# Background weight copies of a macaron block: fourteen early and two later, respaced over the whole first feed-forward

**Trace summary.** How to read it: one execution, slowest core, us unless ns; L and a number is a source line. 1 busy time by engine, 2 the same in 40 slices (tenths; PEclk the granted TensorE clock), 3 DMA queues, 4 the chain that set the end, 5 groups by cost and what they waited for, 6 DMA issues and landing times.

```text
span 1094.2 us, 15935 instructions
## 1 busy us (share of the span) xinstructions
PE 1077.5 (98%) x5862; PEld 902.4 (82%) x5862; DVE 676.3 (62%) x997; ACT 496.4 (45%) x805; POOL 111.3 (10%) x100
## 2 busy tenths in 40 slices
PE   8999999999999999999999999999999999999997
PEld 5788888888878886889778777878999999988876
DVE  3745555555553545886786676669766676573333
ACT  5522223222222224776796676448444544541222
POOL 1000000000000001111111011000000000286340
PEclk9999999999999999999999999999999999999999
DMA  9767888885473652397789677245676676232221
GB/s 345 235 225 275 268 286 288 272 285 173 150 223 104 187 163 58 88 215 161 186 172 206 129 146 164 77 115 141 188 193 173 175 201 185 78 106 97 87 96 77
DMA packets 207720, 191.23 MB, mean 175 GB/s; under 512 B 6588, under 2 KB 182828, under 8 KB 205612
## 3 DMA queue, kind: packets, MB, share of 16 engines
q1 hardware_dynamic: 200064, 146.33, 45.2%
q0 software_dynamic: 7424, 44.04, 16.2%
q10 hardware_dynamic: 172, 0.06, 0.0%
HBM read 186.21 MB, written 44.04 MB: 210 GB/s over the span
## 4 chain that ended last, share of the span: by engine, by line
PE 88%; DVE 5%; ACT 3%; DMA 2%; issue 1%; SPq 0%; DVEq 0%; POOL 0%; ACTq 0%
PE bank L873 27%; PE bank L875 27%; PE bank L874 27%; PE bank L1191 1%; PE bank L893 1%; PE bank L1163 1%; PE bank L1139 1%; PE bank L1140 1%; DMA x_nat<-in_x_dram 1%; ACT w_hi L1344 1%; PE bank L1224 0%; PE bank L919 0%; DMA k_hh_a<-k_hh_a 0%; DVE y L2400 0%; DMA k_hh_b<-k_hh_b 0%
## 5 line engine op out<-in xcount | busy, mean ns | idle before, releaser
L1812 DVE TENSOR_TENSOR w_lo<-w_raw,w_hi 128x1024 fp32r<-128x1024 f32 x99 | 121.2, 1225 | 166.5 <-ACT w_hi L1344 165.9
L873 PE MATMUL bank<-h_hi,w_hi 128*128 128x512 f32 x544 | 222.1, 408 | 0.3 <-DVE h_lo L1892 0.2
L875 PE MATMUL bank<-h_hi,w_lo 128*128 128x512 f32 x544 | 215.4, 396 | 0.0
L874 PE MATMUL bank<-h_lo,w_hi 128*128 128x512 f32 x544 | 215.2, 396 | 0.0
L1344 ACT ACTIVATE w_hi<-w_raw 128x1024 fp32r<-128x1024 f32 x99 | 104.6, 1057 | 205.3 <-PE bank L875 177.1
L873 PEld LDWEIGHTS bank<-h_hi,w_hi 128*128 128x128 f32 x544 | 102.6, 189 | 28.0 <-issue 4.2
L874 PEld LDWEIGHTS bank<-h_lo,w_hi 128*128 128x128 f32 x544 | 102.5, 188 | 26.0 <-issue 2.9
L875 PEld LDWEIGHTS bank<-h_hi,w_lo 128*128 128x128 f32 x544 | 102.4, 188 | 24.7
L1922 DVE TENSOR_TENSOR up_lo<-up_raw,up_hi 128x1024 fp32r<-128x1024 f32 x80 | 86.7, 1085 | 22.3 <-ACT up_hi L1424 22.3
L873 PE MATMUL bank<-combo,up_hi 128*128 128x256 f32 x320 | 90.5, 283 | 0.4 <-DVE kept_u L1929 0.4
L875 PE MATMUL bank<-combo,up_lo 128*128 128x256 f32 x320 | 90.7, 283 | 0.0
(11 more groups left out here) (274 smaller groups left out, 2201.6 us busy)
## 6 DMA issues: line engine op xcount, KB each, us to landing
w_sums<-in_w_ffn_up_dram POOLq DMA_DIRECT2D x24, 1280.0 KB, 8.8
ada_w<-in_w_ada_dram SPq DMA_DIRECT2D x56, 512.0 KB, 3.9
w_raw<-in_w_ffn_up_dram SPq DMA_DIRECT2D x48, 512.0 KB, 6.9
up_raw<-w_sums SPq DMA_DIRECT2D x40, 512.0 KB, 5.4
w_raw<-in_w_in_dram SPq DMA_DIRECT2D x28, 512.0 KB, 4.3
w_sums<-w_sums POOLq DMA_DIRECT2D x8, 1280.0 KB, 10.2
up_raw<-in_w_ffn_up_dram SPq DMA_DIRECT2D x20, 512.0 KB, 4.0
down_raw<-in_w_ffn_down_dram SPq DMA_DIRECT2D x20, 512.0 KB, 3.5
```

Of the source, the lines that this page charges most:

```text
L873: mm(dst, wh, xh, start=start, stop=False, skip_group_check=skip)
L874: mm(dst, wh, xl, start=False, stop=False, skip_group_check=skip)
L875: return mm(dst, wl, xh, start=False, stop=stop, skip_group_check=skip)
L1812: v.tensor_tensor(w_lo[:, s, :], w_raw[:, r, :], w_hi[:, s, :].bitcast(F32), ALU.subtract)\
```

**Old kernel.**

| what | value |
|---|---|
| time, median of 3 runs | 1097.16 us (1095.96 to 1097.3) |
| profiled execution | 1095.96 us, span 1094.2 us |
| TensorE busy (PE) | 1077.5 us, 98% of the span |
| VectorE, ScalarE, GpSimd busy | 676.3 us, 496.4 us, 111.3 us |
| granted TensorE clock | 0.999 of full |
| hardware-queue DMA, software-queue DMA | 146.33 MB, 44.04 MB |
| first and last of the fourteen early copies issued | 59.43 us, 235.99 us |

**Computes.**

```python
def swiglu(h, w_up, w_down):
    gate, up = jnp.split(h @ w_up, 2, axis=-1)
    return (jax.nn.silu(gate) * up) @ w_down

ada = (silu(c) @ w_ada[l] + b_ada[l]).reshape(b, 3, 3, D_MODEL)
shift, scale, gate = ada[:, :, 0], ada[:, :, 1], ada[:, :, 2]
h = modulate(x, g_ffn1[l], shift[:, 0], scale[:, 0])
x = x + 0.5 * gate[:, 0][:, None, :] * swiglu(h, w_ffn1_up[l], w_ffn1_down[l])
h = modulate(x, g_mix[l], shift[:, 1], scale[:, 1])
...   # proj = h @ w_in, two kinds of attention, mix = (...) @ w_out
x = x + gate[:, 1][:, None, :] * mix
h = modulate(x, g_ffn2[l], shift[:, 2], scale[:, 2])
x = x + 0.5 * gate[:, 2][:, None, :] * swiglu(h, w_ffn2_up[l], w_ffn2_down[l])
return rmsnorm(x, g_final)
```

**Modification.** The fourteen copies that GpSimd starts during the first up projection, at `w_used` counts of 4 to 35 in steps of two or three, are issued at counts 6 to 50 in steps of four. The first ten lie in the up projection, the other two in the down projection. All four copies of S4 are issued at counts 54, 57, 60 and 63; two of them were at 32 and 35, and two stood in the mixer behind `repeat_k(1)` and `repeat_k(2)`. Their number, size and sources, and the adding transfers, stay.

```diff
@@ -696,16 +696,16 @@
                 pool.wait_ge(w_used, t)
 
             for r in range(4):
-                copied_after(T_UP1 + 4 + 12 * r // 5)
+                copied_after(T_UP1 + 6 + 4 * r)
                 one_piece(sums_rows(S1, r), pieces_rows(up_a, r), False)
             for r in range(4):
-                copied_after(T_UP1 + 4 + 12 * (r + 4) // 5)
+                copied_after(T_UP1 + 22 + 4 * r)
                 one_piece(sums_rows(S3, r), pieces_rows(gate_a, r), False)
             for r in range(4):
-                copied_after(T_UP1 + 4 + 12 * (r + 8) // 5)
+                copied_after(T_UP1 + 38 + 4 * r)
                 one_piece(sums_rows(S2, r), pieces_rows(gate_a, r), False)
-            for r in range(2):
-                copied_after(T_UP1 + 4 + 12 * (r + 12) // 5)
+            for r in range(4):
+                copied_after(T_DOWN1 + 10 + 3 * r)
                 one_piece(sums_rows(S4, r), pieces_rows(gate_b, r), False)
 
             pool.wait_ge(w_used, T_MIX)
@@ -725,7 +725,6 @@
                 if j in (1, 2):
                     for r in (2 * j - 2, 2 * j - 1):
                         one_piece(sums_rows(S1, r), pieces_rows(up_b, r), True)
-                    one_piece(sums_rows(S4, j + 1), pieces_rows(gate_b, j + 1), False)
                 elif j == 3:
                     for r in range(3):
                         one_piece(sums_rows(S3, r), pieces_rows(up_a, r), True)
```

**Effect.** Run time went up by 0.82%.

The changed kernel took 1105.21 us as a median (1104.71 to 1109.12), against 1097.09 us before (1095.96 to 1097.3): slower by 8.1 us, a ratio of 1.0082 with a 95% interval of 1.0065 to 1.0099. The profiled execution took 1106.69 us with a span of 1104.9 us, which is 10.7 us longer than the span before. Twelve copies, not fourteen, stand at counts 6 to 50; the two of them at 46 and 50 and the four of S4 make six in the down projection.

The account below looks back on a forecast made before the run. The prediction took TensorE to bound the kernel where the change acts. From 1097.16 us it added 0.8 us of new down projection stalls and subtracted 0.2 us for the mixer, giving 1097.8 us, range 1095.8 to 1100.2 us.

Parts of the forecast that it names:

- Thinning the copies in the up projection brings nothing.: Up projection: TensorE is busy for 46.00 of 46 us, so shorter loads there are worth nothing.
- The two copies taken from the mixer bring at most 0.65 us, counted as 0.2.: Mixer window where the two copies stood: TensorE idles 0.65 us, which bounds the gain; 0.2 us counted.
- A copy adds about 2.1 us to a weight load.: Down projection: a 512 KB load takes 6.9 us beside copies, 4.8 us without, so a copy adds about 2.1 us.
- Most of this ends in the lead of two tiles; 0.8 us of stalls remain.: Down projection: a lead of two tiles absorbs most of the load delay, leaving 0.8 us of new stalls.
- Only the copies at counts 46 and 50 meet late loads.: Start of the down projection, where weight loads run late: the 0.8 us of new stalls fall near these two copies.
- The up projection carried 282 GB/s without a stall, so the down projection can carry more than its 210.: Down projection: at most 210 GB/s before the copies, against 282 GB/s in the up projection without a stall.
- The rival named in the prediction, that the late loads find no slack: Down projection: two copies each pass 2.1 us to TensorE, about 1101.4 us; slower by over 0.2% had chance 0.19.

**Why the prediction was wrong.**

The prediction was 1097.8 us, within 0.2% of before; measured were 1105.21 us against 1097.09 us.

The main cause: the six copies put into the first down projection slow weight loads beside them, to 8.45 to 9.48 us on the chain that ended last, and SyncE's queue issues most weight loads there only behind a load of conditioning weights that waits for VectorE, so a slow load delays the load two tiles on. A turn of that ring then takes up to 14.4 us where TensorE needs 9.8 to 11.2 us for two tiles, and TensorE stalls. With all copies left where the change puts them, and only this issue order changed so that the weight loads leave one tile earlier, the kernel took 1097.77 us beside 1098.0 us of the kernel before in the same runs: the whole loss was gone.

Step by step:

- *Thinning the copies in the up projection brings nothing.* Borne out: from 45 to 288 us TensorE waited for no weight part, before or after. But the loads did not get shorter, as it assumed: their median landing rose from 6.9 to 10.1 us. The step of four goes with that, as the other kernel with copies four counts apart had 9.8 us, one with three counts 7.7, and two with the old spacing 7.2 and 7.3; why is open. What is left of the change when the down projection's stalls are gone, 1097.77 us against 1097.14 us for the kernel before with the same issue order, is too small to be told apart.
- *The two copies taken from the mixer bring at most 0.65 us, counted as 0.2.* They brought nothing that shows: the changed kernel was 8.59 us behind at the mixer's 483 us mark and 8.58 us behind at its 613 us mark.
- *A copy adds about 2.1 us to a weight load.* Mis-sized. This was the difference of two medians, 6.9 us in the up projection and 4.8 us in the down projection, and a median mixes loads that meet a copy with loads that do not. Loads on the chain that met one took 9.48, 9.15 and 8.45 us, against 4.65 us for the late load before and 4.95 us for one between two copies: a copy adds 3.5 to 4.8 us. The Trainium skill says on its page "DMA: Bandwidth & Descriptors", in "Issuing engines are not separate DMA queues", that transfers interleave on the same 16 DMA engines whichever engine starts them. The trace agrees: the load that took 9.48 us was SyncE's and the copy beside it GpSimd's, and the DMA engines were busy throughout those 10 us (a share of 1.04), at 354 GB/s.
- *Most of this ends in the lead of two tiles; 0.8 us of stalls remain.* This is the step that failed. The lead was never compared with the whole turn: landing plus 4.3 to 4.9 us for the high part, VectorE's work and the next issue. With 4.95 us of landing the turn is 9.2 us and just fits; with 9.48 us it is 14.4 us and does not. In place of 0.8 us the two halves of the down projection cost 3.93 and 4.00 us, and TensorE waited 7.6 us for low parts instead of 0.7.
- *Only the copies at counts 46 and 50 meet late loads.* Wrong. With only the four copies of S4 moved into the down projection (counts 54 to 63), the second half had 3.5 us of waits and the kernel lost 5.2 us. With only the two copies at 46 and 50 there it lost 2.9 us. The second half has the same ring as the first, and before it was only just fast enough, which a trace without stalls does not show.
- *The up projection carried 282 GB/s without a stall, so the down projection can carry more than its 210.* The argument compared averages over tens of us, which say nothing of a single load: beside one copy the DMA engines had no time to spare for 10 us. Whether that costs anything was decided by the order of the queue. From 305 to 341 us the changed kernel moved 260 GB/s and left TensorE idle for 3.26 us; with the weight loads one tile earlier it moved the same 260 GB/s with TensorE busy for 36.00 of 36 us.

The rival named in the prediction, that the late loads find no slack, had the right mechanism, with two copies in place of six and 2.1 us for each in place of 3.5 to 4.8; its 1101.4 us was short for that.

**What to carry to other kernels.**

Before background traffic is put beside a loop, write down the loop's ring of waits (the steps by which one load sets when a later one can start), with the landing of one load beside that traffic (not a median over all), and compare a whole turn with the work that it feeds; a stage without stalls says nothing of how close it is. Look at what stands ahead of a critical load in its in-order queue: an uncritical load that waits for compute makes the load behind it part of the compute chain. Here moving the critical load ahead of it cost nothing that could be measured and took away a loss of 8 us.

**What the runs showed of the hardware.**

Stalls of TensorE can cost more than their length. In the kernel with only the four copies of S4 moved into the down projection, TensorE was busy 0.53 of 3 us from 384 to 387 us, and then the granted clock fell to 0.50, that is 1.2 of 2.4 GHz, while it was busy again. Eight products in a row started 0.43 us apart instead of 0.24, about 1.5 us lost. In the profile of the changed kernel the clock fell likewise behind a wait of 1.7 us in the mixer (windows: us, busy us of PE, PEld, DVE, ACT and POOL, then the clock, the DMA share and GB/s):

```profile
671.00:672.00 1.00, 0.03 (x1) 0.03 (x1) 0.00 (x0) 1.00 (x2) 0.00 (x0) 1.00 1.02 195
672.00:673.00 1.00, 1.00 (x4) 0.67 (x5) 0.42 (x1) 1.00 (x3) 0.00 (x0) 0.72 1.06 159
673.00:675.50 2.50, 2.50 (x7) 1.92 (x7) 2.23 (x6) 0.78 (x4) 0.00 (x0) 0.50 1.01 195
```

A stall of 2.5 us in the changed kernel's down projection left it at 1.00 (388 to 397 us), so this varies from stall to stall. The Trainium skill's page "TensorE: Matmul & The Clock Gate", section "What's actually happening", tells of two clock states, 1.2 and 2.4 GHz, set by how busy the array has lately been; the rows agree, with 0.50 behind these two stalls and 1.00 ahead of them.
